# Matmuls of the ones matrix ahead of TensorE's waits in the opening of a two-layer decoder trunk

## The chip, the cores and the metric

The kernel runs on all 8 NeuronCores of one Trainium2 chip. The time is the device time of the slowest core, in microseconds (us). Cores 0 to 3 are one die, cores 4 to 7 the other. TensorE has two clock levels, 1.2 and 2.4 GHz; the profile gives the granted clock of a stretch as a share of the higher one, so 0.50 is 1.2 GHz and 1.00 is 2.4 GHz.

## The reference

Two layers work on a sequence batch of 2 x 8192 tokens with 1024 channels. Each layer does this:

```python
h = rms_norm(x, norm1[l]);  z = h @ w_in[l]
x_pool, q, k, v, u_s, v_s, gates = split(z)
y_a = pool_mixer(x_pool, w_pool[l], pool_scale[l]) @ w_proj_a[l]
y_b = swa_attention(rope(norm(q)), rope(norm(k)), v, sinks[l]) @ w_proj_b[l]
y_c = spatial_gating(u_s, v_s, w_s[l], b_s[l], sgu_v_norm[l]) @ w_proj_c[l]
merged = g[0] * y_a + g[1] * y_b + g[2] * y_c        # g = sigmoid(gates)
x = x + merged @ w_out[l]
h = rms_norm(x, norm2[l]);  up = causal_dwconv(h @ w_up[l], conv_w[l], conv_b[l])
gate, val = split(up);  x = x + (silu(gate) * val) @ w_down[l]
```

The attention is a sliding window of 128 in blocks of 128, the pooling is causal over 2 to 16 tokens, the gating works in chunks of 128.

## The kernel before, in words

Each core owns 2048 tokens of one batch element and also computes a halo of 384 tokens before them, so the cores don't exchange anything. Channels lie on the partitions and tokens along the free axis. The mixer part of a layer runs over six tiles of up to 384 tokens (`NMT`), the feed-forward part over five (`NFT`). A tile of the mixer has up to three blocks of 128 tokens, called jobs in the code.

Five programs are written out by hand, one for each engine: TensorE (`tensor_program`), ScalarE (`scalar_program`), VectorE, GpSimd (which also issues the weight loads) and SyncE (which issues the loads and stores of activations). Each engine works through its list in order. Semaphores carry all dependences, and no planner orders anything.

In TensorE's program each step is a small function. `norm(n, c0, c1, b)` multiplies the ones matrix with the squares of chunks c0 to c1 of tile n, which sums them over the channels; each of its matmuls waits until ScalarE has squared that chunk. `kv`, `q` and `pool_in` project a block onto keys and values, queries, and pool channels. `tr` transposes the normed queries and keys, `scores` and `pv` are the two products of attention, `at` transposes its result. `pooled` and `pool_map` are the pooling, `u` and `sgu` the spatial gating. `gate` and `branch` make the 24 gates and 24 branch outputs of a tile, and `wout` the output projection, in 8 steps of 8 matmuls.

PSUM has 8 banks, `ps[:, b, :]`. `held[b]` keeps the semaphore values after which bank b is free again, and `take(b)` waits for them.

The first tile of layer 0 has an order of its own, `first_tile` (L616 and after), since nothing can run beside it yet. The other tiles of the mixer use `tile`, which mixes the gates and branches of one tile with the attention of the next.

The steps that the text below speaks of, in TensorE's order of the first tile, are these: `norm` of tile 0, `kv(0, 0)`, `kv(0, 1)`, `q(0, 1)`, `kv(0, 2)`, `tr(0, 0)`, `pool_in`, `q(0, 2)`, `tr(0, 1)`, `scores(0, 1, 0)`, `q(0, 3)`, `pv(0, 1)`, `kv(0, 3)`, `pooled(0, 0)`, `tr(0, 2)`, `norm` of tile 1 mixed with `scores(0, 2, ...)` and `u`, `at(0, 1)`, `pv(0, 2)`, `gate(0, 0, 0)`, `tr(0, 3)`, `pool_map`, `at(0, 2)`, `scores(0, 3, 0)`, `gate(0, 0, 1)`, `gate(0, 0, 2)`, `scores(0, 3, 1)`, `q(0, 4)`, `sgu(0, 0)`, `kv(0, 4)`, and then gates and branches mixed with tile 1's attention up to `wout(0, 0, 0)` at L739.

ScalarE's list of the first tile has the squares of tile 1 between its other work: chunk 0 ahead of the squares of query block 2 and the copy for `scores(0, 1, 0)`, chunks 3 and 4 ahead of the copy of the pooled values, which `tr(0, 2)` waits for (it takes bank 4 back). The squares wait for tile 1's activations, which SyncE loads in two parts (L2043) once the query weights have landed (L2063). The second part of tile 2's activations is issued after the last query block of tile 1 is normed (L2080), and VectorE norms tile 2 ahead of the last merges of tile 0, for which `wout(0, 0, 0)` waits.

Of the kernel before, what the change touches and what calls it, by code (L numbers as in the profile page):

```python
# [88 lines left out]
def n_mix(l, tau):  # L89
    return 11 * l + tau  # L90
# [264 lines left out]
def jq(l, o):  # L355
    return J0[l] + o, Q0[l] + o - 1


def qk_bank(l, o):

    return 6 if (l, o) == (0, 2) else 2
# [9 lines left out]
def tensor_program(nc, m):  # L371
    t = nc.tensor
    ps = m.ps
# [3 lines left out]
    def take(*banks):  # L377
        for b in banks:
            for s, n in held[b]:
                t.wait_ge(s, n)  # L380
            held[b] = ()

    def norm(n, c0, c1, b):
        x, sq, rs, w, g = m.norm(n)
        if c0 == 0:
            take(b)
        for c in range(c0, c1):
            t.wait_ge(m.a_mn, 8 * n + c + 1)
            t.matmul(ps[:, b, 0:w], lhsT=m.ones[:], rhs=sq[:, c % 4, 0:w], start=(c == 0), stop=(c == 7)).then_inc(m.t_mn, 1)  # L389
        held[b] = ((m.a_rs, 2 * n + 1),)  # L390
# [7 lines left out]
    def kv(l, o):  # L398
        J, Q = jq(l, o)
        h, h0 = h_of(m, l, o)  # L400
        w = 256 if o == 0 else 512
        if o == 0:
            t.wait_ge(m.d_kv, 16 * (l + 1))
        b = qk_bank(l, o) + 1
        ready(l, o)
        take(b)
        for kc in range(8):
            i = t.matmul(ps[:, b, 0:w], lhsT=h[:, kc, h0:h0 + 128], rhs=m.Wkv[:, kc, 0:w], start=(kc == 0), stop=(kc == 7))  # L408
        i.then_inc(m.t_kv, 1)
        held[b] = ((m.a_v, J + 1), (m.a_s2, J + 1), (m.v_qg, J + 1)) + (((m.a_vr, Q + 1),) if o else ())  # L410
# [30 lines left out]
    def tr(l, o):  # L441
        J, Q = jq(l, o)
        take(4)
        psb = ps[:, 4, :].bitcast(BF16)
        t.wait_ge(m.v_qk, J + 1)
        for k in range(4 if o == 0 else 0, 5):
            i = t.transpose(out=psb[:, k * 128:(k + 1) * 128], in_=m.qkn[:, k * 128:(k + 1) * 128], identity=m.ident[:])  # L447
        i.then_inc(m.t_tr, 1)
        held[4] = ((m.a_tr, J + 1),)

    def scores(l, o, kb):
        J, Q = jq(l, o)
        w = job_cols(l, o)[1]
        take(4, 5)
        t.wait_ge(m.a_tr, J + 1)
        for grp in range(2):
            r = slice(grp * 64, (grp + 1) * 64)
            i = t.matmul(ps[:, 4 + grp, :].rearrange("p (a b) -> p a b", a=4)[:, :, 128 - w:128], lhsT=m.qk2[r, (J - 1 + kb) % 2, 512:640],  # L458
                         rhs=m.qk2[r, J % 2, 0:512].rearrange("p (a b) -> p a b", a=4)[:, :, 128 - w:128], start=True, stop=True)
        i.then_inc(m.t_s, 1)  # L460
        held[4] = held[5] = ((m.a_ex, 2 * Q + kb + 1),)
# [26 lines left out]
    def pooled(l, tau):  # L488
        T = NMT * l + tau
        take(4, 5)  # L490
        t.wait_ge(m.a_x, T + 1)
        t.wait_ge(m.d_cp, 16 * 5)
        t.wait_ge(m.d_ab, 48 * (l + 1))
        for k, o in enumerate(tile_jobs(l, tau)):
            tb, w = job_cols(l, o)
            pA = m.poolA4 if job_block(l, o) == 0 else m.poolA
            before = m.xab[T % 2][:, (k - 1) * 256:k * 256] if k else m.xab[(T + 1) % 2][:, 512:768]
            for gr in range(4):
                pr, cc = slice((gr % 2) * 64, (gr % 2) * 64 + 64), gr // 2
                i = t.matmul(ps[pr, 4 + cc, tb:tb + w], lhsT=m.xab[T % 2][:, k * 256 + gr * 64:k * 256 + (gr + 1) * 64],  # L500
                             rhs=pA[:, gr * 2, 128 - w:128], start=True, stop=(o == 1))
                if o > 1:
                    i = t.matmul(ps[pr, 4 + cc, tb:tb + w], lhsT=before[:, gr * 64:(gr + 1) * 64], rhs=pA[:, gr * 2 + 1, :], start=False, stop=True)
        i.then_inc(m.t_px, 1)
        held[4] = held[5] = ((m.a_df, T + 1),)

    def pool_map(l, tau, cc, b):
        T, w = NMT * l + tau, tile_cols(l, tau)
        take(b)
        t.wait_ge(m.a_df, T + 1)  # L510
        t.matmul(ps[:, b, 0:w], lhsT=m.wpbd[:, l, cc, :], rhs=m.diffT[:, cc, 0:w], start=True, stop=True).then_inc(m.t_wp, 1)
        held[b] = ((m.a_wp, 2 * T + cc + 1),)
# [25 lines left out]
    def gate(l, tau, p):  # L538
        T, w, c, n = NMT * l + tau, tile_cols(l, tau), p // 3, p % 3
        G = 24 * T + p  # L540
        b = p % 2
        take(b)
        if p == 0:
            t.wait_ge(m.v_h, 8 * (n_mix(l, tau) + 1))
        if tau == 0 and n == 0:
            t.wait_ge(m.d_gp[c], 16 * (l + 1))
        for kc in range(8):
            i = t.matmul(ps[:, b, 0:w], lhsT=m.Wgp[c][:, n * 8 + kc, :], rhs=m.hM[tau % 2][:, kc, 0:w], start=(kc == 0), stop=(kc == 7))  # L548
        i.then_inc(m.t_g, 1)
        held[b] = ((m.a_g, G + 1),)  # L550
# [62 lines left out]
    t.wait_ge(m.v_ini, 1)  # L613
    t.wait_ge(m.p_ini, 2)

    def first_tile():  # L616
        norm(n_mix(0, 0), 0, 8, 2)
        kv(0, 0)
        kv(0, 1)
        q(0, 1)  # L620
        kv(0, 2)
        tr(0, 0)
        pool_in(0, 0, 0)
        pool_in(0, 0, 1)
        q(0, 2)
        pool_in(0, 0, 2)
        tr(0, 1)
        scores(0, 1, 0)
        norm(n_mix(0, 1), 0, 1, 1)
        scores(0, 1, 1)  # L630
        q(0, 3)
        pv(0, 1)
        kv(0, 3)
        pooled(0, 0)
        tr(0, 2)
        norm(n_mix(0, 1), 1, 4, 1)
        scores(0, 2, 0)
        norm(n_mix(0, 1), 4, 6, 1)
        u(0, 0, 0)
        scores(0, 2, 1)  # L640
        norm(n_mix(0, 1), 6, 7, 1)
        u(0, 0, 1)
        norm(n_mix(0, 1), 7, 8, 1)
        at(0, 1)
        pv(0, 2)
        gate(0, 0, 0)
        tr(0, 3)
        pool_map(0, 0, 0, 2)
        at(0, 2)
        scores(0, 3, 0)  # L650
        pool_map(0, 0, 1, 3)
        gate(0, 0, 1)
        gate(0, 0, 2)
        scores(0, 3, 1)
        q(0, 4)
        sgu(0, 0)
        kv(0, 4)
        pv(0, 3)
        gate(0, 0, 3)
        gate(0, 0, 4)  # L660
        branch(0, 0, 0)
        gate(0, 0, 5)
        at(0, 3)
        kv(0, 5)
        q(0, 5)
        branch(0, 0, 1)
        tr(0, 4)
        gate(0, 0, 6)
        branch(0, 0, 2)
        pool_in(0, 1, 0)  # L670
        scores(0, 4, 0)
        pool_in(0, 1, 1)
        pool_in(0, 1, 2)
        branch(0, 0, 3)
        scores(0, 4, 1)
        branch(0, 0, 4)
        q(0, 6)
        pv(0, 4)
        kv(0, 6)
        gate(0, 0, 7)  # L680
        branch(0, 0, 5)
        at(0, 4)
        branch(0, 0, 6)
        gate(0, 0, 8)
        branch(0, 0, 7)
        tr(0, 5)
        u(0, 1, 0)
        scores(0, 5, 0)
        u(0, 1, 1)
        branch(0, 0, 8)  # L690
        scores(0, 5, 1)
        gate(0, 0, 9)
        gate(0, 0, 10)
        branch(0, 0, 9)
        pv(0, 5)
        gate(0, 0, 11)
        gate(0, 0, 12)
        tr(0, 6)
        branch(0, 0, 10)
        gate(0, 0, 13)  # L700
        at(0, 5)
        branch(0, 0, 11)
        branch(0, 0, 12)
        gate(0, 0, 14)
        scores(0, 6, 0)
        gate(0, 0, 15)
        branch(0, 0, 13)
        branch(0, 0, 14)
        gate(0, 0, 16)
        branch(0, 0, 15)  # L710
        scores(0, 6, 1)
        gate(0, 0, 17)
        norm(n_mix(0, 2), 0, 1, 2)
        gate(0, 0, 18)
        branch(0, 0, 16)
        pooled(0, 1)
        gate(0, 0, 19)
        branch(0, 0, 17)
        norm(n_mix(0, 2), 1, 2, 2)
        gate(0, 0, 20)  # L720
        norm(n_mix(0, 2), 2, 3, 2)
        branch(0, 0, 18)
        norm(n_mix(0, 2), 3, 4, 2)
        branch(0, 0, 19)
        norm(n_mix(0, 2), 4, 5, 2)
        gate(0, 0, 21)
        norm(n_mix(0, 2), 5, 8, 2)
        branch(0, 0, 20)
        pv(0, 6)
        gate(0, 0, 22)  # L730
        branch(0, 0, 21)
        gate(0, 0, 23)
        pool_map(0, 1, 0, 3)
        pool_map(0, 1, 1, 2)
        at(0, 6)
        branch(0, 0, 22)
        branch(0, 0, 23)
        sgu(0, 1)
        wout(0, 0, 0)  # L739
        wout(0, 0, 1)  # L740
        wout(0, 0, 2)
        wout(0, 0, 3)
        wout(0, 0, 4)
        wout(0, 0, 5)
        wout(0, 0, 6)
        wout(0, 0, 7)
# [1501 lines left out]
```

## Time and profile before

| what | us |
|---|---|
| median of 3 runs | 1926.0 (1925.64 to 1926.01) |
| the profiled execution's own time | 1924.34 |
| its span, on the slowest core (core 2) | 1923.3 |
| TensorE busy in the span | 1848.3 (96%) |
| VectorE busy in the span | 1368.0 (71%) |
| ScalarE busy in the span | 919.0 (48%) |

The span runs from the first to the last instruction of a core; the profiled execution took 1.04 us more than it. The busy share is that of the profile's page. A matmul's drawn duration includes the time in which it drains, so that the next one starts before it ends; the distance between the starts is what a matmul costs in a row of them.

### The profile page before, as it was taken

What the parts mean: (1) busy time and instruction counts of PE and PEld (TensorE: products, weight loads), DVE (VectorE), ACT (ScalarE), POOL (GpSimd) and SP (SyncE); (2) the same over time, 40 slices, a digit from 0 to 9 for tenths busy, and PEclk for the clock granted to TensorE, in tenths of its full rate; (3) what the DMA queues carried; (4) which work ended last, traced back from release to release, by engine and by line L of the source; (5) the groups of instructions that cost most, each with busy time, mean ns of one, the idle gap of its engine ahead of it and who ended that gap; (6) DMA issues with size and microseconds to landing.
All of it is one profiled execution on the core that took longest, in us unless ns stands there. A gap on an engine that the chain in (4) does not pass through costs nothing.

```text
span 1923.3 us, 37272 instructions; the slowest of 8 cores (1917.3 to 1923.3 us)
## 1 busy us (share of the span) xinstructions
PE 1848.3 (96%) x11797; PEld 1059.7 (55%) x11797; DVE 1368.0 (71%) x2556; ACT 919.0 (48%) x1569; POOL 176.3 (9%) x166
## 2 busy tenths in 40 slices
PE   4889999999999999999996999999999999999999
PEld 1465555655555555555553766555566555555555
DVE  5776677675795959594964777767658777768684
ACT  3554463553362626262633645545434554546362
POOL 4211011012200000000103110100121000000000
PEclk9899999999999999999998999999999999999999
DMA  9952202209993030303926423021199721211102
GB/s 183 179 108 70 79 26 75 87 2 194 185 172 112 1 112 1 112 1 95 167 85 106 83 69 99 22 75 53 64 186 185 149 76 40 67 49 58 53 19 58
DMA packets 106173, 171.01 MB, mean 89 GB/s; under 512 B 8960, under 2 KB 75776, under 8 KB 105984
## 3 DMA queue, kind: packets, MB, share of 16 engines
q0 software_dynamic: 31856, 63.41, 20.7%
q1 hardware_dynamic: 72832, 104.51, 17.8%
q8 instruction: 103, 1.69, 0.4%
q10 hardware_dynamic: 1296, 0.69, 0.1%
q14 instruction: 86, 0.70, 0.1%
HBM read 197.36 MB, written 34.64 MB: 121 GB/s over the span
## 4 chain that ended last, share of the span: by engine, by line
PE 93%; DMA 3%; DVE 2%; issue 1%; ACT 1%; POOL 0%; DVEq 0%; SPq 0%; ACTq 0%; POOLq 0%
PE ps L595 33%; PE ps L548 18%; PE ps L608 16%; PE ps L581 6%; PE ps L566 6%; PE ps L408 3%; PE ps L421 3%; PE ps L534 2%; PE ps L389 2%; PE ps L435 1%; DMA xr<-xw 1%; PE ps L458 1%; DMA Wq<-wq 1%; PE ps L472 1%; PE ps L447 1%
## 5 line engine op out<-in xcount | busy, mean ns | idle before, releaser
L595 PE MATMUL ps<-hF,Wup 128*128 128x438 bf16 (+3 forms) x3520 | 648.3, 342 | 0.0
L1563 DVE SCALAR_TENSOR_TENSOR acc<-ps,vecs_s,acc 128x436 f32<-128x436 f32 (+3 forms) x880 | 530.1, 650 | 46.2 <-ACT acc L1081 44.1
L1081 ACT ACTIVATE acc<-ps,vecs_s 128x436 f32<-128x436 f32 (+3 forms) x440 | 308.3, 702 | 448.3 <-PE ps L595 441.8
L595 PEld LDWEIGHTS ps<-hF,Wup 128*128 128x128 bf16 x3520 | 341.3, 97 | 293.2
L548 PE MATMUL ps<-hM,Wgp 128*128 128x384 bf16 (+3 forms) x2304 | 394.4, 315 | 3.7 <-ACT th L1071 3.6
L608 PE MATMUL ps<-gT,Wdn 128*128 128x436 bf16 (+3 forms) x1760 | 317.9, 341 | 0.1
L548 PEld LDWEIGHTS ps<-hM,Wgp 128*128 128x128 bf16 x2304 | 223.9, 99 | 127.6 <-issue 8.1
L608 PEld LDWEIGHTS ps<-gT,Wdn 128*128 128x128 bf16 x1760 | 170.1, 97 | 144.2 <-issue 0.2
L1531 DVE SCALAR_TENSOR_TENSOR th<-th,ps 128x384 f32<-128x384 f32 (+3 forms) x288 | 149.1, 518 | 120.9 <-PE ps L566 112.1
L1071 ACT ACTIVATE th<-ps 128x384 f32<-128x384 f32 (+3 forms) x288 | 132.3, 463 | 158.5 <-PE ps L548 118.7
L1581 DVE TENSOR_TENSOR xf<-ps,xf 128x436 f32<-128x436 f32 (+3 forms) x80 | 47.6, 596 | 164.5 <-PE ps L608 164.5
L1573 DVE TENSOR_TENSOR gT<-acc 128x436 bf16<-128x436 f32 (+3 forms) x220 | 129.4, 588 | 7.0 <-ACT acc L1088 5.9
L581 PE MATMUL ps<-merged,Wout 128*128 128x384 bf16 (+3 forms) x768 | 122.0, 316 | 8.3 <-DVE th L1531 5.3
L1088 ACT ACTIVATE acc<-acc 128x436 f32<-128x436 f32 (+3 forms) x220 | 120.0, 545 | 9.9 <-DVE acc L1563 9.8
L1899 POOL TENSOR_TENSOR sm<-sm,cst 128x10 f32<-128x10 f32 (+1 forms) x37 | 72.6, 1963 | 563.2 <-DVE sm L1431 563.2
L581 PEld LDWEIGHTS ps<-merged,Wout 128*128 128x128 bf16 x768 | 74.2, 99 | 49.4 <-issue 11.2
L1020 ACT ACTIVATE ex<-ps 128x1024 bf16<-128x1024 f32 (+2 forms) x70 | 68.3, 975 | 52.2 <-PE ps L458 52.1
L408 PE MATMUL ps<-Wkv,hM 128*128 128x512 bf16 (+1 forms) x296 | 72.3, 390 | 9.1 <-DVE hM L1399 6.4
L566 PE MATMUL ps<-attnT,Wgp 128*128 128x384 bf16 (+3 forms) x384 | 73.1, 313 | 0.0
L421 PE MATMUL ps<-Wq,hM 128*128 128x512 bf16 x280 | 69.3, 392 | 0.2 <-issue 0.2
L1552 DVE SCALAR_TENSOR_TENSOR xr<-ps,xr 128x384 f32<-128x384 f32 (+2 forms) x88 | 46.7, 531 | 29.9 <-PE ps L581 29.9
L1421 DVE TENSOR_TENSOR qkg<-ps,rows_s 128x512 f32<-128x512 f32 x35 | 24.1, 688 | 55.2 <-ACT sqr L996 55.2
(138 smaller groups left out, 1567.4 us busy)
## 6 DMA issues: line engine op xcount, KB each, us to landing
Wup<-wup POOLq DMA_DIRECT2D x44, 512.0 KB, 24.4
Wgp<-wgp POOLq DMA_DIRECT2D x16, 1024.0 KB, 33.4
x<-xr SPq DMA_DIRECT2D x72, 192.0 KB, 1.9
Wdn<-wdn POOLq DMA_DIRECT2D x16, 704.0 KB, 58.8
xr<-xw SPq DMA_DIRECT2D x40, 192.0 KB, 3.7
xf<-x SPq DMA_DIRECT2D x32, 218.0 KB, 2.8
x<-xf SPq DMA_DIRECT2D x32, 218.0 KB, 2.2
xf<-x SPq DMA_DIRECT2D x32, 205.0 KB, 3.3
```

Of the source, the lines that this page charges most:

```text
L408: i = t.matmul(ps[:, b, 0:w], lhsT=h[:, kc, h0:h0 + 128], rhs=m.Wkv[:, kc, 0:w], start=(kc == 0), stop=(kc == 7))
L421: i = t.matmul(ps[:, b, :], lhsT=h[:, kc, h0:h0 + 128], rhs=m.Wq[:, kc, :], start=(kc == 0), stop=(kc == 7))
L548: i = t.matmul(ps[:, b, 0:w], lhsT=m.Wgp[c][:, n * 8 + kc, :], rhs=m.hM[tau % 2][:, kc, 0:w], start=(kc == 0), stop=(kc == 7))
L566: i = t.matmul(ps[:, b, 0:w], lhsT=m.Wgp[c][:, w0 + kk, :], rhs=buf[:, kk, 0:w], start=(kk == 0), stop=(kk == nk - 1))
L581: i = t.matmul(ps[:, b, 0:w], lhsT=m.Wout[c][:, kc, :], rhs=m.merged[:, kc, 0:w], start=(kc == 0), stop=(kc == 7))
L595: i = t.matmul(ps[:, b, 0:w], lhsT=m.Wup[j][:, gv, kc, :], rhs=m.hF[:, kc, 0:w], start=(kc == 0), stop=(kc == 7))
L608: i = t.matmul(ps[:, b, 0:w], lhsT=m.Wdn[c][:, j, :], rhs=m.gT[:, j, 0:w], start=(j == 0), stop=(j == NJ - 1))
L1071: a.activation(out=m.th[G % 5][:, 0:w], in_=ps[:, p % 2, 0:w], func=AF.Tanh, scale=0.5).then_inc(m.a_g, 1)
L1081: a.activation(out=m.acc[:, v % 3, gv, 0:w], in_=ps[:, (2 * v + gv) % 5, 2:2 + w], func=AF.Identity, scale=m.vecs[:, l, 62 + ch * 3 + 2:62 ...
L1531: v.scalar_tensor_tensor(out=th, in0=th, scalar=1.0, in1=ps[:, 6 + p % 2, 0:w], op0=ALU.add, op1=ALU.mult).then_inc(m.v_g, 1)
L1563: v.scalar_tensor_tensor(out=acc, in0=ps[:, (2 * q + gv) % 5, k:k + w], scalar=m.vecs[:, l, 62 + ch * 3 + k:62 + ch * 3 + k + 1], in1=acc, ...
L1573: v.tensor_tensor(out=m.gT[:, j, 0:w], in0=m.acc[:, q % 3, 0, 0:w], in1=m.acc[:, q % 3, 1, 0:w], op=ALU.mult).then_inc(m.v_mu, 1)
```

## The change

A function `warm(b, n)` is added to TensorE's program. It takes bank b and issues n matmuls of the ones matrix with itself (128 x 128 by 128 columns) into the first 128 columns of that bank. Nothing reads them, and they signal nothing. It is called ten times in the first tile ahead of its output projection, with 240 matmuls in all, and once right before `wout(0, 0, 0)` with 36. The first `norm` call is split in two, so that 24 of the matmuls stand between chunks 5 and 6. No other engine's program changes.

```diff
+    def warm(b, n):
+        take(b)
+        for k in range(n):
+            t.matmul(ps[:, b, 0:128], lhsT=m.ones[:], rhs=m.ones[:], start=True, stop=True)
+
     def first_tile():
-        norm(n_mix(0, 0), 0, 8, 2)
+        norm(n_mix(0, 0), 0, 6, 2)
+        warm(0, 24)
+        norm(n_mix(0, 0), 6, 8, 2)
+        warm(0, 64)
         kv(0, 0)
+        warm(0, 40)
         kv(0, 1)
         q(0, 1)
         kv(0, 2)
+        warm(0, 8)
         tr(0, 0)
...
         tr(0, 1)
+        warm(0, 16)
         scores(0, 1, 0)
...
         pooled(0, 0)
+        warm(0, 44)
         tr(0, 2)
         norm(n_mix(0, 1), 1, 4, 1)
+        warm(0, 8)
         scores(0, 2, 0)
...
         gate(0, 0, 0)
+        warm(7, 10)
         tr(0, 3)
         pool_map(0, 0, 0, 2)
+        warm(7, 12)
         at(0, 2)
+        warm(7, 14)
         scores(0, 3, 0)
...
         sgu(0, 1)
+        warm(0, 36)
         wout(0, 0, 0)
```

## Rows read from the trace of the kernel before

**Rows 1.** The page's slices: TensorE's busy tenths and its granted clock.
```profile
PE   4889999999999999999996999999999999999999
PEclk9899999999999999999998999999999999999999
```
**Rows 2.** Spans of two cores and their mean granted clock.
```profile
core 2: 1923.3 us, clock 0.989
core 6: 1923.0 us, clock 0.989
```
**Rows 3.** Timeline, core 2, SyncE and ScalarE: start, duration, instruction, [idle before, releaser].
```profile
30.85 1.17 SPq L2043 DMA_DIRECT2D xr<-xw  x2
...
42.97 0.52 ACT L943 ACTIVATE msq<-xr 128x384 bf16<-128x384 f32 x1 [4.15 <-DMA xr<-xw]
...
54.41 0.94 ACT L943 ACTIVATE msq<-xr 128x384 bf16<-128x384 f32 x2 [8.03 <-DMA xr<-xw]
```
**Rows 4.** Timeline of TensorE, core 2, scores(0, 1, 0), end of pooled, tr(0, 2).
```profile
44.93 0.18 PE L458 MATMUL ps<-qk 64*128 64x16 bf16 x2 [1.46 <-ACT qk L1012]
...
52.51 0.25 PE L503 MATMUL ps<-poolA_s,xab 128*64 128x128 bf16 x2
56.53 0.69 PE L447 MATMUL ps<-ident,qkn 128*128 128x128 bf16 x5 [3.77 <-ACT diffT L1035]
```
**Rows 5.** Stretches, core 2: length, busy by engine, granted clock, DMA share, GB/s.
```profile
56.00:62.00 6.00, 5.22 (x22) 2.40 (x23) 4.82 (x9) 3.82 (x7) 2.49 (x1) 0.50 1.06 164
...
71.00:76.00 5.00, 5.00 (x21) 2.63 (x20) 3.90 (x6) 2.89 (x3) 2.87 (x1) 0.50 1.09 172
99.00:107.00 8.00, 7.84 (x66) 5.26 (x64) 7.79 (x18) 4.70 (x9) 5.50 (x8) 1.00 0.45 82
107.00:121.00 14.00, 13.82 (x149) 10.81 (x150) 11.03 (x25) 11.79 (x21) 3.08 (x3) 1.00 1.04 206
```
**Rows 6.** Timeline of TensorE, core 2: pv(0, 2), tr(0, 3), at(0, 2), scores(0, 3, 0), kv(0, 4).
```profile
65.00 0.64 PE L472 MATMUL ps<-Vaug,ex 128*128 128x65 bf16 x16 [1.09 <-ACT attnT L1027]
...
67.33 0.44 PE L447 MATMUL ps<-ident,qkn 128*128 128x128 bf16 x5 [0.81 <-DVE attn_tm L1481]
...
68.88 0.38 PE L484 MATMUL ps<-ident,attn_tm 128*128 128x128 bf16 x4 [1.00 <-ACT qk L1012]
70.31 0.61 PE L458 MATMUL ps<-qk 64*128 64x512 bf16 x2 [1.05 <-ACT attnT L1027]
...
78.00 1.90 PE L408 MATMUL ps<-Wkv,hM 128*128 128x512 bf16 x8
```
**Rows 7.** Chain that ended last, core 2: 16 gate matmuls of 260 columns, twice.
```profile
71.25 3.47 PE ps L548 x16
...
80.39 1.77 PE ps L548 x16
```
**Rows 8.** Timeline of TensorE, core 3: tr(0, 2) and pv(0, 2).
```profile
54.42 0.44 PE L447 MATMUL ps<-ident,qkn 128*128 128x128 bf16 x5 [0.96 <-ACT diffT L1035]
...
61.06 0.64 PE L472 MATMUL ps<-Vaug,ex 128*128 128x65 bf16 x16 [1.01 <-ACT attnT L1027]
```
**Rows 9.** Timeline of TensorE, core 1: pv(0, 2) and kv(0, 4).
```profile
61.97 0.64 PE L472 MATMUL ps<-Vaug,ex 128*128 128x65 bf16 x16 [0.92 <-ACT attnT L1027]
...
73.06 1.90 PE L408 MATMUL ps<-Wkv,hM 128*128 128x512 bf16 x8
```
**Rows 10.** Timeline of ScalarE, core 2: squares of tile 2, last gates of tile 0.
```profile
121.71 0.52 ACT L943 ACTIVATE msq<-xna 128x384 bf16<-128x384 f32 x1 [2.21 <-DMA xna<-xw]
...
131.17 0.67 ACT L1071 ACTIVATE th<-ps 128x260 f32<-128x260 f32 x2
```
**Rows 11.** Timeline of TensorE, core 2: first output projection, and tile 1's first gate.
```profile
134.48 8.87 PE L581 MATMUL ps<-merged,Wout 128*128 128x260 bf16 x64 [3.63 <-DVE th L1531]
143.19 1.46 PE L548 MATMUL ps<-hM,Wgp 128*128 128x384 bf16 x8
```
**Rows 12.** Timeline of TensorE, core 6: tr(0, 2), and tile 1's first gate.
```profile
55.17 0.69 PE L447 MATMUL ps<-ident,qkn 128*128 128x128 bf16 x5 [4.94 <-ACT diffT L1035]
...
143.94 1.46 PE L548 MATMUL ps<-hM,Wgp 128*128 128x384 bf16 x8
```

## The prediction

> **What bounds the kernel now.** I read the page's slices first [rows 1]. The first row shows TensorE nearly always busy behind the opening, so a microsecond gained before about 143 us reaches the end if nothing later takes it back. The second row shows where its clock is below 2.4 GHz; one of the low slices is the second, 48 to 96 us. The table of cores [rows 2] says that cores 2 and 6 end last, 0.3 us apart, both with a mean clock of 0.989. Then I read the timelines of the opening.
>
> Two landings of tile 1's activations hold the opening up to 56 us. SyncE issues them at 30.85, ScalarE can square chunk 0 at 42.97, after 4.15 us of waiting, and chunks 3 and 4 at 54.41, after 8.03 us [rows 3]. The work behind each in ScalarE's list waits with it: `scores(0, 1, 0)` starts at 44.93 and `tr(0, 2)` at 56.53, 3.77 us after TensorE had done `pooled` [rows 4]. No edit touches a load or the semaphore it waits for, so what TensorE gains ahead of 56.53 is lost again there. What the edits can change is the clock with which it goes on.
>
> That clock is 0.50 from 56 to 62 us and again from 71 to 76, with a granted 1.00 between the two [rows 5]. Each fall comes behind a sparse stretch: the 3.77 us ahead of `tr(0, 2)` [rows 4], and the waits of 0.81, 1.00 and 1.05 us ahead of `tr(0, 3)`, `at(0, 2)` and `scores(0, 3, 0)` [rows 6]. The third place is the wait of 3.63 us ahead of the first output projection [rows 11].
>
> **The change part by part: what a matmul of the ones costs.** The 16 gate matmuls of 260 columns take 3.47 us at the low clock and 1.77 us at the high one [rows 7], 0.217 and 0.111 us each. By columns, one of 128 is 0.107 and 0.055 us. The upper bound at the high clock is 0.088: five transposes of 128 columns in 0.44 us with their draining counted [rows 6]. I take 0.055, since in the same row a single tail makes up the rest.
>
> The Trainium skill speaks against this price. Its page "TensorE: Matmul & The Clock Gate", section "Back-to-back issue gap", gives about 81 ns per matmul for a stream of weight load and matmul at 128 columns, more than its own 56 ns for an isolated one. By 81 ns the blocks of 10, 12 and 14 would take 0.81, 0.97 and 1.13 us, just filling their waits and overrunning the last by 0.1; the sum would lose about that. The rows of the transposes leave room for both.
>
> **The blocks up to 45 us** (24, 64, 40, 8 and 16 matmuls) stand in waits for ScalarE and VectorE. If they lift the clock, the projections of blocks 0 to 2 finish earlier and TensorE waits longer at 44.93. I count 0. If they run at 0.107 us and 40 of them (4.3 us) delay `kv(0, 1)` by 1.6 us at most, the same landing takes it back: 0 from that side too.
>
> **44 matmuls ahead of `tr(0, 2)`** take 44 x 0.055 = 2.4 us of the 3.77 (3.9 us at the upper bound, 0.1 late). 1.3 us stay idle on core 2 and 2.5 on core 6, whose wait was 4.94 [rows 12]. I take it that the clock stays up. What that gives is read from core 3, where the wait was only 0.96 us: from `tr(0, 2)` to `pv(0, 2)` it took 61.06 - 54.42 = 6.64 us [rows 8]. Core 2 took 65.00 - 56.53 = 8.47 [rows 4, 6]. Gain 1.83 us, between 0 (clock falls anyway) and 1.83. TensorE's own gain would be larger, but ScalarE's squares and exponentials are late next; core 3's 6.64 has them in it. The 8 matmuls ahead of `scores(0, 2, 0)`, 0.44 us, lie in its wait for ScalarE's copy.
>
> **10, 12 and 14 matmuls** take 0.55, 0.66 and 0.77 us in waits of 0.81, 1.00 and 1.05 [rows 6], so nothing behind them is late, and 2.0 of 2.9 idle us are filled. Bank 7 had been emptied long before. The measure is core 1: from `pv(0, 2)` to `kv(0, 4)` 73.06 - 61.97 = 11.09 us [rows 9], against 78.00 - 65.00 = 13.00 on core 2 [rows 6]. Gain 1.91 us, between -1.0 (all three blocks at the low clock: 1.07 - 0.81, 1.28 - 1.00 and 1.50 - 1.05) and 1.91.
>
> **From `kv(0, 4)` to the output projection.** Core 2 is now 3.74 us ahead. The gates, branches and attention of tile 1 shift together. One thing from outside is in the way: the second part of tile 2's activations, for which ScalarE waited 2.21 us until 121.71 [rows 10]. It is issued after the queries of tile 1 are normed, and so moves up too, and so do the output weights. Between 99 and 107 us the DMA engines are 0.45 busy, from 107 to 121 they are full [rows 5]. So 8 x 0.55 = 4.4 us of free transfer time stand ahead of the full stretch, enough for 3.74, but not every hole can be filled. I take a loss of 0.7 us (bounds 0 and 3.74), nearer to the full shift for that reason. TensorE reaches the output projection 3.0 us earlier.
>
> **36 matmuls ahead of `wout(0, 0, 0)`.** `take(0)` makes the first wait for ScalarE's read of gate 22, which starts at 131.17 [rows 10]; they begin at about 131.7 and take 2.0 us, ending 0.8 before 134.48. Queued behind them is the projection alone. The 64 matmuls of 260 columns take 143.19 - 134.48 = 8.71 us [rows 11]; at 0.111 each they take 7.1. Gain 1.6 us, between -1.1 (36 x 0.107 = 3.85 us) and 1.6.
>
> **Sum, core 2:** 1.83 + 1.91 - 0.7 + 1.6 = 4.6 us. From tile 1's first gate to the end it has 1923.3 - 143.19 = 1780.1 us [rows 2, 11], which stays. 1923.3 - 4.6 = 1918.7. Core 6 starts `tr(0, 2)` at 55.17; with 6.64 + 11.09, the 56.48 + 0.7 from `kv(0, 4)` to the projection and 7.1 us it would reach tile 1's first gate at 137.2 instead of 143.94 [rows 12] and, with its 1779.1 us after that, end at 1916.3. So core 2, whose landing was the latest, still ends last. With the 1.04 us around the span the profiled execution would take 1919.7 instead of 1924.34. The median before was 1926.0, 1.7 above that execution; I subtract the same 4.6: **1921.4 us**.
>
> **The rivals.**
> 1. *The clock falls anyway in what stays idle ahead of `tr(0, 2)`.* For it: core 6 keeps 2.5 us idle even with the block, and `scores(0, 1, 0)` has a longer wait than before, since TensorE arrives earlier, so that the stretch before may be slow. Against it: on core 3, 0.96 us of waiting did not bring the clock down. The first 1.83 us go: gain 2.8, time 1923.2.
> 2. *Tile 2's activations don't land earlier.* Then `wout(0, 0, 0)` stays where it is, and the 3.7 us turn into a longer wait there. For it: the DMA engines are full from 107 to 121. Against it: the 4.4 free us ahead. Gain only 1.6, time 1924.4.
> 3. *The other side: the blocks run at the low clock and hold back what is queued behind them.* The place is each block's end; it decides where 0.107 us times the block is longer than the wait. Ahead of `tr(0, 2)` 44 x 0.107 = 4.7 us against 3.77 costs 0.9, the three small blocks cost 1.0, the 36 cost 1.1: 3.0 us, and no projection gets faster. Time 1929.0. Against it: in the stretches 71 to 76 and 134 to 138 the clock rose after a few microseconds of work.
> 4. *The blocks don't hold the clock, without being in the way.* Matmuls of 128 columns of ones may count for less than projections; the trace of before has none. Time 1926.0.
>
> **How the numbers follow.** The forecast has 0.53, with its own range 1920.0 to 1922.8 (loss at the DMA queue 0 to 1.5 us, other landings on the slowest core about 1 us either way). Rival 1 has 0.20, rival 2 0.12, rival 3 0.07, rival 4 0.08. Leaving out rival 3 and some of rival 4 and of gains beyond the range, the range is 1919.6 to 1925.0. 0.2% of 1926.0 is 3.9 us, about what a measurement of this kernel can tell from no change. The line of 1922.1 lies inside the forecast's own range: I give four fifths of 0.53 and a third of rival 1, and so 0.49 to faster; 0.06 to slower, since rival 3 at 3.0 us is itself near that line; 0.45 to same.
>
> **What would show each step.** Granted clock 1.00 on most cores from 56 to 62, 71 to 76 and 134 to 138. From `tr(0, 2)` to `pv(0, 2)` about 6.6 us, from there to `kv(0, 4)` about 11.1, the 64 projection matmuls in 7.1. Squares of chunks 3 and 4 of tile 1 at about 54.4 as before. Those of tile 2 that waited until 121.71 at about 118.7. The prediction is wrong if `tr(0, 2)` starts later than its copy by ScalarE allows, or if the wait ahead of the output projection grows by what was gained.

## The result and the profile after

The change makes the kernel a little faster: the ratio to before is 0.9982 with a 95% interval of 0.9975 to 0.9989, which is 3.5 us of 1926. The medians are 1922.7 us after and 1925.8 us before, 20 runs each, 3.1 us apart. In some runs one die is slowed as a whole, whichever kernel it is; the ratios, and the medians in the sections below where they are called medians of undisturbed runs, leave those out.

The forecast was 1921.4. The gain is real, but only about three quarters of what was worked out, and it lies just under the 0.2% that I had set as the line between faster and same. The measured 1922.7 is inside the forecast's own range, near its upper end, and nearer to the time of rival 1 (1923.2) than to the forecast's.

These are the page's slices of the kernel after (its slowest core is now core 1), to be held against [rows 1]. The second digit of the clock row, 48 to 96 us, has gone from 8 to 9. (The other low digit, at 1008 us, reads 7 instead of 8 on this core; the change is far from it.) The first digit of TensorE's busy row has gone from 4 to 6 and stands for matmuls that nobody reads.

```profile
PE   6899999999999999999996999999999999999999
...
PEclk9999999999999999999997999999999999999999
```

The table of cores, to be held against [rows 2]: spans from 1916.4 to 1921.9. The core that had been last, core 2, is 5.1 us shorter, core 6 is 6.6 us shorter, and core 1 is 3.0 us longer. A change of the slowest core has to be read over all eight, since the landings ahead of 56 us differ from core to core and from one execution to the next.

```profile
core 1: 1921.9 us, clock 0.992
core 2: 1918.2 us, clock 0.994
...
core 6: 1916.4 us, clock 0.992
```

Core 2 shows how much that is. Its `tr(0, 2)` starts 2.9 us earlier than before [rows 4], which is more than half of its 5.1 us; the same step of core 1 starts 1.6 us later than before (56.27 against 54.70).

```profile
53.63 0.57 PE L447 MATMUL ps<-ident,qkn 128*128 128x128 bf16 x5 [3.21 <-ACT diffT L1052]
```

So I cut the timelines of TensorE of all eight cores at the same five starts: `tr(0, 2)`, `pv(0, 2)`, `kv(0, 4)`, `wout(0, 0, 0)`, and tile 1's first gate. Each number is the mean over the eight cores of one profiled execution, in us:

| from ... to ... | before | after |
|---|---|---|
| start of `tr(0, 2)` | 55.0 | 54.7 |
| `tr(0, 2)` to `pv(0, 2)` | 7.87 | 7.06 |
| `pv(0, 2)` to `kv(0, 4)` | 11.97 | 11.10 |
| `kv(0, 4)` to `wout(0, 0, 0)` | 56.99 | 57.49 |
| `wout(0, 0, 0)` to tile 1's first gate | 9.06 | 7.51 |
| from there to the end | 1780.0 | 1780.2 |
| mean span | 1920.9 | 1918.0 |

The first, second and fourth stretch of work got shorter, the third longer, and the 1780 us behind them stayed. The mean core gained 2.9 us: 0.8, 0.9 and 1.5 from the three places of the change, less 0.5 in the third stretch, and 0.3 from earlier landings, less 0.2 at the end. The next lines are TensorE's timeline on core 1, the slowest.

```profile
50.95 2.63 PE L619 MATMUL ps<-ones 128*128 128x128 bf16 x44
56.27 0.44 PE L447 MATMUL ps<-ident,qkn 128*128 128x128 bf16 x5 [2.68 <-ACT diffT L1052]
...
59.08 1.87 PE L534 MATMUL ps<-hM,Wu 128*128 128x260 bf16 x8
...
61.37 1.05 PE L534 MATMUL ps<-hM,Wu 128*128 128x260 bf16 x8
...
63.85 0.64 PE L472 MATMUL ps<-Vaug,ex 128*128 128x65 bf16 x16 [0.92 <-ACT attnT L1044]
64.33 1.05 PE L548 MATMUL ps<-hM,Wgp 128*128 128x260 bf16 x8
65.22 0.72 PE L619 MATMUL ps<-ones 128*128 128x128 bf16 x10
66.19 0.44 PE L447 MATMUL ps<-ident,qkn 128*128 128x128 bf16 x5 [0.26 <-DVE attn_tm L1498]
...
69.62 1.94 PE L548 MATMUL ps<-hM,Wgp 128*128 128x260 bf16 x16
...
74.95 1.90 PE L408 MATMUL ps<-Wkv,hM 128*128 128x512 bf16 x8
```

L619 is the new block. The 44 matmuls fill half of the gap ahead of `tr(0, 2)`, 2.68 us stay idle, and the clock falls all the same on this core: the first 8 matmuls of `u` take 1.87 us, the second 8, at the high clock, 1.05. Behind `pv(0, 2)` the small blocks cut the wait of 0.81 to 0.26 [rows 6], and the 16 gate matmuls run at the high clock, 1.94 us as drawn, where the chain of before has 3.47 at the low clock [rows 7]. From `pv(0, 2)` to `kv(0, 4)` every one of the eight cores takes 11.10 us, within 0.01.

Then the wait for tile 2's activations, ScalarE's timeline and TensorE's on core 1. It is the line that answers to [rows 10].

```profile
120.29 0.52 ACT L960 ACTIVATE msq<-xna 128x384 bf16<-128x384 f32 x1 [3.88 <-DMA xna<-xw]
```
```profile
120.95 0.32 PE L389 MATMUL ps<-msq,ones 128*128 128x384 bf16 x1 [1.61 <-ACT msq L960]
...
122.45 1.89 PE L548 MATMUL ps<-hM,Wgp 128*128 128x260 bf16 x8
...
131.44 2.17 PE L619 MATMUL ps<-ones 128*128 128x128 bf16 x36 [0.86 <-ACT th L1088]
134.21 0.94 PE L581 MATMUL ps<-merged,Wout 128*128 128x260 bf16 x7 [0.61 <-DVE th L1548]
135.40 6.49 PE L581 MATMUL ps<-merged,Wout 128*128 128x260 bf16 x57 [0.25 <-DVE merged L1561]
141.72 1.46 PE L548 MATMUL ps<-hM,Wgp 128*128 128x384 bf16 x8
```

ScalarE waited 3.88 us, TensorE stood 1.61 us behind it, and its clock fell there (the gate at 122.45 takes 1.89 us, the one at 64.33 took 1.05; the granted clock from 122 to 124 us is 0.54). This is a fourth place where the clock can fall, and no block stands there. From the landing, at the 120.29 of ScalarE's line, to the projection at 134.21 core 1 takes 13.9 us. The other seven cores take 12.8 to 12.9, core 0 for example:

```profile
118.45 0.52 ACT L960 ACTIVATE msq<-xna 128x384 bf16<-128x384 f32 x1 [3.34 <-DMA xna<-xw]
```
```profile
131.31 0.94 PE L581 MATMUL ps<-merged,Wout 128*128 128x260 bf16 x7 [0.61 <-DVE th L1548]
```

The projection goes at the high clock. It is in two pieces because `wout` waits for VectorE's last merge ahead of its eighth matmul; that wait takes 0.25 us here and did not show before [rows 11].

### The profile page after: what moved, and what is told of

It reads as the page before. It is cut to its first block, busy times and chain, and to the rows that moved or that the text cites. A ratio compares the mean times of both kernels' runs of the same rounds, so it can differ in the third digit from the quotient of the medians.

```text
span 1921.9 us, 37824 instructions; the slowest of 8 cores (1916.4 to 1921.9 us)
## 1 busy us (share of the span) xinstructions
PE 1858.8 (97%) x12073; PEld 1076.0 (56%) x12073; DVE 1367.9 (71%) x2556; ACT 919.9 (48%) x1569; POOL 176.0 (9%) x166
## 4 chain that ended last, share of the span: by engine, by line
PE 91%; DMA 4%; DVE 2%; issue 1%; ACT 1%; POOL 0%; DVEq 0%; SPq 0%; ACTq 0%; POOLq 0%
PE ps L595 33%; PE ps L548 17%; PE ps L608 16%; PE ps L581 6%; PE ps L566 6%; PE ps L408 3%; PE ps L421 3%; PE ps L389 2%; PE ps L435 1%; PE ps L534 1%; DMA xr<-xw 1%; DMA Wq<-wq 1%; PE ps L458 1%; DMA xna<-xw 1%; PE ps L472 1%
```

## The experiments

All kernels were profiled once, and cut at the same starts. "Low after `tr`" counts the cores whose stretch from `tr(0, 2)` to `pv(0, 2)` was 7.1 us or more; with the clock up it was 6.6 to 6.8. "Gap" is the mean time from the end of `pooled` to `tr(0, 2)`, whatever fills it. Over all these profiles `tr(0, 2)` starts anywhere from 52.9 to 57.4 us, so a difference of a few tenths between two kernels' means is not resolved. Ratios are to before, timed in the same session.

| kernel | gap | `tr` to `pv` | low after `tr` | `pv` to `kv` | `kv` to `wout` | `wout` to gate | ratio (95%) |
|---|---|---|---|---|---|---|---|
| before | 3.8 | 7.87 | 7 of 8 | 11.97 | 56.99 | 9.06 | 1 |
| full change | 4.9 | 7.06 | 3 | 11.10 | 57.49 | 7.51 | 0.9982 (0.9975 to 0.9989) |
| e1: only the 36 | 3.2 | 7.77 | 7 | 12.36 | 57.03 | 7.52 | 0.9991 (0.9982 to 1.0000) |
| e2: all but the 36 | 4.3 | 7.04 | 3 | 11.12 | 57.29 | 9.09 | 0.9987 (0.9977 to 0.9998) |
| e3: from the 44 on | 3.6 | 6.76 | 0 | 11.13 | 57.82 | 7.51 | 0.9971 (0.9958 to 0.9983) |
| e4: without the 44 | 4.3 | 8.01 | 8 | 11.10 | 57.98 | 7.48 | 0.9989 (0.9980 to 0.9998) |
| e6: 72 for the 36 | 5.4 | 7.23 | 5 | 11.10 | 58.80 | 7.09 | 0.9983 (0.9974 to 0.9993) |
| e7: full, late weights | 4.8 | 6.91 | 2 | 11.10 | 55.24 | 7.52 | 0.9966 (0.9953 to 0.9979) |
| e8: before, late weights | 4.4 | 7.79 | 8 | 12.22 | 55.29 | 9.08 | 0.9987 (0.9978 to 0.9997) |
| e9: 60 for the 44 | 4.9 | 6.91 | 2 | 11.10 | 57.06 | 7.52 | 0.9977 (0.9967 to 0.9987) |
| e11: e3, late weights | 3.7 | 6.78 | 0 | 11.16 | 55.34 | 7.52 | 0.9964 (0.9953 to 0.9976) |
| e12: e3 without 10, 12, 14 | 4.3 | 7.26 | 2 | 12.10 | 57.37 | 7.51 | 0.9995 (0.9985 to 1.0004) |
| e13: e11 with 60 | 3.8 | 6.80 | 1 | 11.10 | 55.27 | 7.57 | 0.9965 (0.9950 to 0.9979) |

**The projection's block alone.**

```diff
-        warm(0, 24)
...
-        warm(7, 14)
...
         sgu(0, 1)
         warm(0, 36)
         wout(0, 0, 0)
```


> Only the 36 matmuls ahead of the first output projection stay; the ten blocks before them are left out. Theory (each block works alone, in its own stretch): the opening is as before, with a mean over the cores of about 7.9 us from tr(0,2) to pv(0,2) and 12.3 from there to kv(0,4), and the projection takes 7.5 us on every core instead of 8.7 to 9.9; time 1.5 us below before. Rival (the projection was fast because the opening blocks had changed what stands ahead of it): the projection takes 8.7 us or more again; time within 0.5 us of before.

The projection takes 7.52 us on every core, and the opening is as before. 0.9991 is 1.7 us, with an interval that just reaches no gain; the stretch itself leaves no doubt. The theory held; the rival fell.

**The opening's blocks alone.**

```diff
         sgu(0, 1)
-        warm(0, 36)
         wout(0, 0, 0)
```


> Only the ten blocks of the opening stay; the 36 matmuls ahead of the output projection are left out. Theory: tr(0,2) to pv(0,2) 6.7 to 7.6 us, pv(0,2) to kv(0,4) 11.1 on every core, the projection back at 8.7 to 9.9; the time is 1.5 to 2 us below before, since some of the 2 us won on the mean core go into the wait for tile 2's activations. Rival (that wait takes all of it): the stretch from kv(0,4) to the projection grows by as much as was won, to about 59 us, and the time is that of before.

The projection is back at 9.09 us. The opening gives 0.83 us and 0.85 us on the mean core, and the stretch behind it takes 0.3 of that. The ratio, 2.5 us, is a little more than expected. The stretch does not grow to 59 us, so the rival fell. 1.7 and 2.5 us add to 4.2, the full change has 3.5; the intervals allow both.

**Without the first five blocks.**

```diff
-        warm(0, 24)
-        warm(0, 64)
-        warm(0, 40)
-        warm(0, 8)
-        warm(0, 16)
```


> The first five blocks (24, 64, 40, 8 and 16 matmuls, up to 45 us) are left out, the six from the 44 on stay. Theory (tile 1's landings take back whatever these five win): the time is that of the full change within 0.5 us, tr(0,2) starts at the same 54 to 56 us. Rival (they hold the clock up to 45 us, which the blocks behind them need): more cores have the low clock after tr(0,2), the stretch to pv(0,2) is 7.5 us or more on most, and the time is 0.5 to 1 us above the full change. A second rival: without them TensorE reaches pooled later, so less stays idle ahead of tr(0,2), and the clock falls on fewer cores; 0.5 us below the full change.

The second rival came true as far as the clock goes: TensorE ends `pooled` later, less stays idle, and no core has the low clock after `tr(0, 2)`. The ratio is 0.9971 against 0.9982 of the full change. That is 2.1 us, more than any of the three expected, but with only four undisturbed runs and overlapping intervals; and the mean spans of the two profiles, 1918.1 and 1918.0 us, show no gain. `tr(0, 2)` starts at 54.7 as in the full change, so the landing does take back what these blocks win.

The next lines are core 5 of this kernel: 1.27 us idle behind the 44, and `tr` to `pv` in 6.84 us. On core 1 of the full change, shown above, it was 2.68 us idle and 7.58.

```profile
50.83 2.63 PE L619 MATMUL ps<-ones 128*128 128x128 bf16 x44
54.73 0.44 PE L447 MATMUL ps<-ident,qkn 128*128 128x128 bf16 x5 [1.27 <-ACT diffT L1047]
...
61.57 0.64 PE L472 MATMUL ps<-Vaug,ex 128*128 128x65 bf16 x16 [1.05 <-ACT attnT L1039]
```

**Without the 44 and the 8 behind it.**

```diff
         pooled(0, 0)
-        warm(0, 44)
         tr(0, 2)
         norm(n_mix(0, 1), 1, 4, 1)
-        warm(0, 8)
         scores(0, 2, 0)
```


> The 44 matmuls ahead of tr(0,2) and the 8 ahead of scores(0,2,0) are left out, all others stay. Theory (they hold the clock from 54 to 61 us on five of eight cores): the stretch from tr(0,2) to pv(0,2) is 8 to 8.5 us on nearly every core, against 6.7 to 7.6 with them; the rest is as in the full change; time 0.8 to 1.3 us above the full change. Rival (ScalarE sets this stretch anyway): 7.5 us at most and no difference in time.

All eight cores are slow in the stretch, 8.01 us against 7.06; three of them are under 7.9, and one at 8.96, so the spread is wider than expected. The stretch of 54 to 61 us of core 2 in this kernel has a granted clock of 0.58, that of core 5 of the kernel before this one has 1.00. The columns are those of [rows 5].

```profile
54.00:61.00 7.00, 6.74 (x34) 3.14 (x31) 5.46 (x11) 4.02 (x7) 2.49 (x1) 0.58 1.08 177
```
```profile
54.00:61.00 7.00, 5.13 (x44) 3.18 (x44) 5.62 (x11) 5.66 (x10) 2.49 (x1) 1.00 1.07 166
```

TensorE is busy for 5.13 us there instead of 6.74, with ten more matmuls (eight of them are the block that e4 leaves out), and ScalarE is the busier one now. The medians of undisturbed runs are 1923.2 us here and 1922.5 for the full change, 0.7 apart, about the 0.8 expected, which the intervals can't tell from none. Behind `pv(0, 2)` the small blocks give their 11.10 us here too, although the clock had been low: each place stands by itself.

**72 matmuls ahead of the projection.**

```diff
-        warm(0, 36)
+        warm(0, 72)
         wout(0, 0, 0)
```


> The full change with 72 instead of 36 matmuls ahead of the output projection. Theory (0.055 us each, and a block costs what it is longer than its wait): the 72 take 4.0 us, the wait behind ScalarE's gate leaves 2.8, so the projection starts 1.2 to 1.3 us later than in the full change on every core and still takes 7.5 us; time 1.2 us above the full change. Rival (0.081 us each): 5.8 us, 3 us late.

Core 1 of this kernel:

```profile
129.17 4.18 PE L619 MATMUL ps<-ones 128*128 128x128 bf16 x72 [0.86 <-ACT th L1088]
133.18 7.26 PE L581 MATMUL ps<-merged,Wout 128*128 128x260 bf16 x64
140.28 1.46 PE L548 MATMUL ps<-hM,Wgp 128*128 128x384 bf16 x8
```

From start to start the 72 take 133.18 - 129.17 = 4.01 us, 0.056 each, and so on all eight cores. That settles the price at the high clock. The projection starts 1.3 us later on the mean core (58.80 against 57.49), as expected. But it then takes 7.09 us, not 7.5: by then VectorE's last merge is done, and the 64 matmuls run in one piece. So the cost was 0.9 us and not 1.2, and the ratio, 0.9983, doesn't show it.

**The output weights' loads later.** SyncE's load of the second part of tile 2's activations (960 KB) is issued at about the same time as GpSimd's eight loads of the output weights (256 KB each).

```diff
+        power_v(0, 1)
         for c in range(8):
             load_out(0, c)
-        power_v(0, 1)
```


> The full change, and the eight loads of the output weights are issued behind GpSimd's power_v(0,1) (111 to 114 us) instead of ahead of it (100 to 104 us). Theory (part of what the opening wins goes into ScalarE's wait for the second part of tile 2's activations, which shares the DMA engines with these 2 MB): that part lands 6 us or more earlier, ScalarE's wait of 2.4 to 3.9 us is gone, the stretch from kv(0,4) to the projection goes from a mean of 57.5 to 55.3 us or less, time 1.5 to 2.5 us below the full change. Rival (VectorE, which can norm tile 2 only behind gate 23, sets the stretch): the landing moves but the stretch stays at 57 us. Second rival: the weights land too late, the 64 projection matmuls take more than 7.5 us.

Issue to landing of both, core 1, the full change and then this kernel. The columns are count, size of one, median us to landing.

```profile
Wout<-wout POOLq DMA_DIRECT2D x8, 256.0 KB, 15.6
xna<-xw SPq DMA_DIRECT2D x1, 960.0 KB, 17.7
```
```profile
Wout<-wout POOLq DMA_DIRECT2D x8, 256.0 KB, 9.4
xna<-xw SPq DMA_DIRECT2D x1, 960.0 KB, 5.6
```

The activations land 12 us sooner after their issue, and ScalarE doesn't wait for them any more. The stretch from `kv(0, 4)` to the projection is 55.24 us on every core within 0.01, where the full change had 56.7 to 59.3. The projection is no longer than before, so the weights are in time. The ratio is 0.0016 below the full change's, 3.1 us, more than expected, and rests on four runs. The mean stretch lost 2.25 us and that of the full change's slowest core 4.0, its fallen clock included; that the time follows the slowest core is the likely reason, but it isn't shown.

**The same with the kernel before.**


> The kernel before with that move of the output weights' loads alone. Theory: the stretch from kv(0,4) to the projection shrinks from 57.0 to about 55.3 us here too, time 1 to 1.7 us below before: less than in the full change, whose wait was longer. Rival (the wait for these activations cost nothing before the change): time as before.

55.29 us against 56.99: the wait cost 1.7 us on the mean core before the change too, and 2.5 us in the time, more than the 1 to 1.7 expected. The rival fell, and so did my reading of that wait as mostly harmless before.

**Both together.**

```diff
-        warm(0, 24)
...
-        warm(0, 16)
...
+        power_v(0, 1)
         for c in range(8):
             load_out(0, c)
-        power_v(0, 1)
```


> Only the six blocks from the 44 on, and the late loads of the output weights. Theory: both gains add, tr(0,2) to pv(0,2) 6.6 to 6.9 us and 11.1 to kv(0,4) on all cores, then 55.3 to the projection; time 1 us below e3_from_44's and the lowest of all, 1918.5 to 1919.5. Rival: the gains overlap, time as e3_from_44.

The ratio is 0.9964, 6.9 us below before and 3.5 below the full change; the median of undisturbed runs is 1918.6 us. It is the lowest of all, as expected, but only the steps from before and from the full change are clear. Against e3 it is 1.3 us lower by the ratios, and against e7 0.7 by the medians, which the intervals can't tell from none.

**A longer block in the gap.**

```diff
         pooled(0, 0)
-        warm(0, 44)
+        warm(0, 60)
         tr(0, 2)
```


> The full change with 60 instead of 44 matmuls ahead of tr(0,2). Theory (what decides the clock behind tr(0,2) is how long TensorE stays idle ahead of it; in the kernels with the 44, the cores that had it low were those whose gap from pooled to tr(0,2) was 4.8 us or more): 0.9 us more of that gap is filled, so nearly all cores take 6.6 to 6.8 us from tr(0,2) to pv(0,2), where 13 of 32 took about 7.6 in the four kernels with the first five blocks and the 44; time 0.3 to 0.8 us below the full change. Rival (the first five blocks themselves bring the clock down, whatever stands in the gap): a third of the cores still take 7.6 us.

Two of eight cores are slow, and they are the two with the longest gaps, 6.08 and 5.69 us; cores with 4.9 to 5.4 us, which went either way with the 44, all kept the clock. That fits the idle time. It hardly speaks against the rival: two of eight is not clearly fewer than a third, nor than the 13 of 32. The ratio is 0.0005 lower, inside the noise.

**Without the small blocks.**

```diff
         gate(0, 0, 0)
-        warm(7, 10)
         tr(0, 3)
         pool_map(0, 0, 0, 2)
-        warm(7, 12)
         at(0, 2)
-        warm(7, 14)
         scores(0, 3, 0)
```


> Only the 44, the 8 ahead of scores(0,2,0) and the 36 stay; the first five blocks and the 10, 12 and 14 are left out. Theory (the waits of 0.8, 1.0 and 1.05 us let the clock fall behind pv(0,2), and the three small blocks alone hold it): pv(0,2) to kv(0,4) takes 11.8 to 13.0 us on most cores, against 11.1 with them; time 0.8 to 1.2 us above e3_from_44's. Rival (a clock that is up at pv(0,2) stays up by itself): 11.1 us on all cores and no difference.

Core 3 of this kernel, `tr(0, 3)` to `kv(0, 4)`:

```profile
66.09 0.44 PE L447 MATMUL ps<-ident,qkn 128*128 128x128 bf16 x5 [0.81 <-DVE attn_tm L1490]
...
69.80 3.67 PE L548 MATMUL ps<-hM,Wgp 128*128 128x260 bf16 x16
...
76.57 1.90 PE L408 MATMUL ps<-Wkv,hM 128*128 128x512 bf16 x8
```

The wait of 0.81 us is back, and so are the 3.67 us. Seven of eight cores take 11.8 to 12.9 us again. The three blocks, 36 matmuls that cost nothing, are worth 1.0 us on the mean core. The time rose by 4.6 us, from 0.9971 to 0.9995, where 0.8 to 1.2 had been expected. In the profile two cores also have the low clock after `tr(0, 2)`, 0.5 us on the mean core, and 1.5 us stand behind tile 1's first gate (1781.7 against 1780.2 us). Nothing in the edit explains that part. It was seen in e4 as well (1781.2); it stays open.

**60 matmuls where the clock was up already.**


> As e11_from_44_late_wout with 60 instead of 44. Theory: there the clock was up on every core already, so nothing is won, and a core whose gap ahead of tr(0,2) is under 3.4 us starts it later by the difference; time within 0.4 us of e11's. Rival: 0.5 us or more below it.

The ratio is 0.9965, as e11. Four cores show a gap of 3.29 us, the length of the 60 matmuls: there the block itself is what `tr(0, 2)` waits for. It cost nothing that can be measured. One core, behind a gap of 5.63 us, had the low clock in spite of the longer block.

## Why the prediction was nearly right, step by step

**Nothing is won ahead of 56 us.** Right: `tr(0, 2)` starts at 54.7 us on the mean core, before it was 55.0, and with or without the first five blocks. But the cost that I gave these blocks, 0, was wrong in its sign for what follows. In the kernels that have them and the 44 (the full change, e2, e6, e7), 13 of 32 cores had the low clock after `tr(0, 2)`; in those without them (e3, e11, e12) 2 of 24. I had named a reason in rival 1, that TensorE arrives earlier and stands longer, and had not put it into the sum. The longer gaps of the table (4.3 to 5.4 us against 3.6 to 4.3) fit that reason; that the gap decides by itself is not shown.

**44 matmuls, 1.83 us on core 2.** The price of 0.055 us was right: 0.056 in e6. That the clock stays up, which I had taken for granted, was not. Core 3's 6.64 us was the right target: five of eight cores reached 6.72. The other three took 7.6 to 7.7. So the forecast and rival 1 were both true, on different cores. Since the time is that of the slowest, rival 1 counted: core 1 lost 7.58 - 6.64 = 0.94 us.

The Trainium skill's page "TensorE: Matmul & The Clock Gate", section "Back-to-back issue gap", gives about 81 ns at 128 columns for a stream of weight load and matmul. The 4.01 us of the 72 matmuls disagree with that for this stream, and agree with the page's 56 ns for the isolated gap.

**10, 12 and 14 matmuls, 1.91 us.** The target was right to 0.01 us: 11.10 on all cores against core 1's 11.09 [rows 9]. The gain of 1.91 us is that of core 2; the mean core had 0.87 to gain. e12 shows that these blocks and no others do it.

**From `kv(0, 4)` to the projection, a loss of 0.7 us.** This is the step that failed, on the core that counts. On the mean core the loss was 0.5, but on core 1 the stretch took 59.26 us instead of the 57.2 of the sum, 2.1 too much. Two things are in it. From `kv(0, 4)` to the squares that wait for tile 2 core 1 took 45.3 us, where core 2 had 43.7 before [rows 6, 10]: a loss of 1.6 where I had 0.7. And from there to the projection it took 13.9 instead of 12.8 [rows 10, 11], since the clock fell behind that wait, which I had not priced at all (one core of e3 shows the same, with 59.2 us for the stretch). I had counted 4.4 us of free transfer time and taken it for nearly enough. The load took 17.7 us to land on core 1, and 16.1 on core 2 before. Moving the output weights out of its way brought it to 5.6 (e7). Rival 2 had the landing stand still. It didn't: on the mean core the waiting squares start 1.7 us earlier than before, with `kv(0, 4)` 2.0 earlier. So only a part of what that rival describes came about.

**36 matmuls, 1.6 us.** The clock was held on every core (7.51 to 7.52 us, 1.5 less than before on the mean core), and e1 and e2 show that the block alone does it. The 7.1 us that I took from the gate's pace left out that the projection's eighth matmul waits for VectorE's last merge. At the low clock this had been hidden. It costs 0.4 us, shown by the 7.09 of e6.

**The sum.** For core 2 I had tile 1's first gate at 143.19 - 4.6 = 138.6 us. The slowest core was core 1, at 141.72. Of the 3.1 us between, 0.9 are the clock after `tr(0, 2)`, 2.1 the activations of tile 2 and the clock behind their wait, 0.4 the merge, less 0.3 since its landing of tile 1 was that much earlier than core 2's had been. The two profiled executions are not placed alike: that of before was 1.5 us below the median of its kernel's runs, that of after 0.2 above. And core 1 is now 3.9 us above the mean core, where core 2 was 2.4 above. So the single profiles differ by 1.5 us only, the medians by 3.1 and the mean spans by 2.9.

The method is the deeper reason why 4.6 was too much. All its terms are those of core 2, which had the low clock at all three places. The mean core gained 0.8, 0.9 and 1.5 and lost 0.5, which makes 2.7. That the measured 3.1 falls into the range is due to a range that was wide enough for this, and not to a sum that was right.

**Rivals 3 and 4.** Both fell. From 56 to 62 us the granted clock was 1.00 on five of eight cores, from 71 to 76 and from 134 to 138 on all eight. The clock was held at the two later places everywhere, so the blocks do what the change says. The argument against rival 3 was read loosely, as from 71 to 76 us the granted clock of before was 0.50 throughout [rows 5]. Where a block met the low clock, as the 8 ahead of `scores(0, 2, 0)` on core 1 after rival 1 had struck, it still lay in the wait for ScalarE's copy.

## What to carry over

Matmuls that nobody reads can keep TensorE's clock up through a wait, and cost nothing as long as they end before it does. Each place works by itself, so put blocks where TensorE bounds the stretch behind them, and read the result over all cores. A block in a place where the gain is taken back anyway may not be free: it moves the idle time to the next gap, and there more cores had the low clock.

When a stretch gets faster, look at the loads that it issues. Here the loads that weren't urgent were issued with the one that was, and undoing that was worth 2.5 us before the change and 3.1 after it, nearly as much as the whole change (3.5). And add up gains over the mean core, or over several: those of the core that happens to be last are the largest.

## What was not expected of the hardware

The same gap ahead of `tr(0, 2)` did not decide alike on all cores. With the first five blocks and the 44, one core had the low clock behind a gap of 4.84 us and another kept the high one behind 5.34; without any block there (e1), one core took 7.85 us from `tr(0, 2)` to `pv(0, 2)` behind a gap of 1.44 and another 6.64 behind 2.07; e11 has a core that kept it behind 5.58, e12 one that lost it behind 5.37. So one profile of the slowest core can show such a change as a gain or as nothing.

A 960 KB load took 17.7 us beside 2 MB of weights that had been issued at about the same time, and 5.6 us without them, on the same core.
